# Hybrid mLSTM and gMLP step on eight cores: the late loads are issued in another order behind two counts, and the selecting matrix is cast three steps later

**Profile.** One profiled execution on the slowest core, in us unless ns is written; L12 is line 12 of the kernel. 1 busy time (PEld: TensorE's weight loads), 2 busy tenths in 40 slices (PEclk: granted clock), 3 DMA queues, 4 the chain that ended last, 5 costly groups with the idle time before them and its releaser, 6 DMA issues.

```text
span 847.1 us, 13169 instructions; the slowest of 8 cores (827.4 to 847.1 us)
## 1 busy us (share of the span) xinstructions
PE 814.8 (96%) x5050; PEld 730.4 (86%) x5050; DVE 397.8 (47%) x677; ACT 274.2 (32%) x403; POOL 74.2 (9%) x77
## 2 busy tenths in 40 slices
PE   3899999999999999999999999999979999999995
PEld 1499999998998888888888888887979999999995
DVE  2665857876741224232333233313334654666763
ACT  1265657567541013111211121111324233222242
POOL 1042614300000000000000000000020000000011
PEclk9788888888999999999999999999998999999997
DMA  8988766555661003100310024200476445235651
GB/s 258 334 299 243 225 203 189 163 175 154 192 182 66 1 0 100 50 1 1 90 39 22 1 74 151 100 1 8 131 229 202 152 128 151 75 107 171 187 164 53
DMA packets 29885, 107.39 MB, mean 127 GB/s; under 512 B 3544, under 2 KB 3800, under 8 KB 28544
## 3 DMA queue, kind: packets, MB, share of 16 engines
q1 hardware_dynamic: 26208, 90.44, 34.5%
q0 software_dynamic: 3328, 14.85, 5.6%
q10 hardware_dynamic: 288, 1.26, 0.6%
HBM read 97.22 MB, written 9.32 MB: 126 GB/s over the span
## 4 chain that ended last, share of the span: by engine, by line
PE 92%; DMA 4%; SPq 2%; DVE 1%; issue 1%; POOL 0%; POOLq 0%; DVEq 0%; ACT 0%; ACTq 0%
PE blk L907 36%; PE blk L952 33%; PE blk L923 6%; PE side L1034 5%; DMA mod_b<-w_mod 2%; PE side L1073 2%; SPq L489 1%; DMA bsr<-b_s 1%; PE side L1071 1%; PE side L1006 1%; PE side L1052 1%; PE blk L889 1%; DMA state_d<-run_state 1%; PE blk L877 1%; PE side L1093 1%
## 5 line engine op out<-in xcount | busy, mean ns | idle before, releaser
L907 PE MATMUL blk<-whi,hrem 128*128 128x512 f32 x896 | 283.1, 392 | 0.0
L907 PEld LDWEIGHTS blk<-whi,hrem 128*128 128x128 f32 x896 | 168.3, 188 | 37.7 <-issue 1.7
L952 PE MATMUL blk<-hown,whi 128*128 128x272 f32 (+1 forms) x848 | 180.8, 310 | 0.0
L907 PE MATMUL blk<-wlo,hrem 128*128 128x512 f32 x448 | 174.9, 390 | 0.0
L1266 DVE TENSOR_TENSOR wlo<-wlo_raw,whi 128x1024 fp32r<-128x1024 f32 x111 | 140.1, 1283 | 70.8 <-ACT whi L674 68.0
L952 PEld LDWEIGHTS blk<-hown,whi 128*128 128x128 f32 x848 | 148.3, 207 | 0.2
L952 PE MATMUL blk<-hown,wlo 128*128 128x272 f32 (+1 forms) x424 | 134.6, 318 | 0.0
L674 ACT ACTIVATE whi<-wlo_raw 128x1024 fp32r<-128x1024 f32 x111 | 114.3, 1051 | 61.0 <-DMA wlo_raw<-w_units 60.9
L1361 DVE SCALAR_TENSOR_TENSOR kslot<-blk,ew,kslot 128x256 fp32r<-128x256 f32 x56 | 27.1, 483 | 219.3 <-ACT vslot L725 219.3
L723 ACT ACTIVATE kslot<-blk,ew 128x256 fp32r<-128x256 f32 x56 | 26.6, 475 | 263.0 <-PE blk L907 247.9
L907 PEld LDWEIGHTS blk<-wlo,hrem 128*128 128x128 f32 x448 | 84.2, 188 | 17.2
(11 more groups left out here) (278 smaller groups left out, 980.2 us busy)
## 6 DMA issues: line engine op xcount, KB each, us to landing
wlo_raw<-w_units SPq DMA_DIRECT2D x111, 512.0 KB, 4.2
hrem_raw<-x_rem SPq DMA_DIRECT2D x14, 512.0 KB, 6.4
mod_a<-w_mod SPq DMA_DIRECT2D x12, 512.0 KB, 14.8
own_d<-stage SPq DMA_DIRECT2D x20, 272.0 KB, 4.8
wlo_end_raw<-w_units SPq DMA_DIRECT2D x9, 512.0 KB, 4.3
hrem_raw<-w_gate SPq DMA_DIRECT2D x4, 1024.0 KB, 6.1
run_state<-state POOLq DMA_DIRECT2D x4, 514.0 KB, 5.7
state_d<-run_state POOLq DMA_DIRECT2D x4, 514.0 KB, 4.2
```

The lines of the kernel that those rows point to most:

```text
L907: last = nc.tensor.matmul(b[:, c, :], hrem[l][:, 2 * s.g + c, K, :], w_part(r, n)[:, k * 512:(k + 1) * 512], start=(K == 0 and q == 0), st ...
L952: last = nc.tensor.matmul(b[:, f, 0:hi - lo], w_part(l, n)[:, k * DH + f * P:k * DH + (f + 1) * P], src[r][:, K, lo:hi], start=(K == 0 and ...
```

**Timings so far.**

| what | us |
|---|---|
| median of 3 runs (lowest, highest) | 832.8 (831.81, 921.15) |
| profiled execution, slowest core (span) | 847.1 (core 1, mean granted clock 0.949) |
| spans of cores 0 to 3 in it | 845.9, 847.1, 827.4, 829.6 |
| spans of cores 4 to 7 in it | 832.0, 831.2, 831.7, 828.6 |
| TensorE busy on core 1 | 814.8 (96% of the span) |
| VectorE, ScalarE, GpSimd busy | 397.8, 274.2, 74.2 |

**Reference program.**

```python
q, k, v, o, z_a, g_if, u, v_b, z_b, g_a, g_b = split_cols(h @ w_in)
h_a, Cn, nn_, mn = mlstm_bidir(heads(q) * (DH_A ** -0.5), heads(k), heads(v), if_pre, C0, n0, m0, n_chunks)
y_a = jax.nn.sigmoid(o) * h_a * jax.nn.silu(z_a)
y_b = u * spatial_gate(v_b, g_sgu, w_s, b_s, n_chunks) * jax.nn.silu(z_b)   # w_s: wsT, wsC; b_s: bsr; u*silu(z_b): uz
merged = jax.nn.sigmoid(g_a) * (y_a @ w_proj_a) + jax.nn.sigmoid(g_b) * (y_b @ w_proj_b)
return x + gate[:, None] * (merged @ w_out), Cn, nn_, mn
# inside a head: m_t = max(a, max(Dm)) is brought to all partitions with `select`, the causal mask is `tri` (trim)
```

**Patch.** The count "small" is split: "ws" (wsT, wsC) and "more" (bsr, sel_raw, trim). No late load is issued before `after(0)`. sel_raw and trim go behind `after(1)` with bsr, qT moves from `after(1)` to `after(2)`, Sh[0] from `after(2)` to `after(3)`, Sh[1] from `after(3)` to `after(4)`, behind GpSimd's power of vss. VectorE no longer waits at LATE+2; the cast of sel_raw to sel moves to LATE+5, behind the scaling of the mixing weights there. The wait of TensorE for the five loads is gone; its wait for the cast (cm_parts) stays.

```diff
--- before.py
+++ after.py
@@ -340,7 +340,7 @@
         s_loaded, s_init, s_made = [sem(f"s_loaded{s}") for s in range(2)], sem("s_init"), sem("s_made")
         s_stored = [sem(f"s_stored{s}") for s in range(2)]
         kT_made, v_made, vb_made = sem("kT_made"), sem("v_made"), sem("vb_made")
-        late_loaded = {n: sem(f"late_{n}") for n in ("small", "q", "o", "u", "gb", "xown")}
+        late_loaded = {n: sem(f"late_{n}") for n in ("ws", "more", "q", "o", "u", "gb", "xown")}
         ga_loaded = [sem(f"ga_loaded{s}") for s in range(2)]
         sh_loaded = [sem(f"sh_loaded{s}") for s in range(2)]
         z_sig, pb_made = sem("z_sig"), sem("pb_made")
@@ -607,21 +607,23 @@
                 def after(step):
 
                     pool.wait_ge(w_used, STEPS[LATE + step].units[-1] + 1)
-                small = late_loaded["small"]
-                for place, source in ((sel_raw[:, :, :], select), (wsT[:, :, :], ws_t), (wsC[:, :, :], ws_ctx), (trim[:, :, :], tri)):
-                    pool.dma_start(place, source).then_inc(small, 16)
                 after(0)
-                pool.dma_start(bsr[:, :, :], b_s).then_inc(small, 16)
+                for place, source in ((wsT[:, :, :], ws_t), (wsC[:, :, :], ws_ctx)):
+                    pool.dma_start(place, source).then_inc(late_loaded["ws"], 16)
                 pool.dma_start(uz[:, :, :], own_d[2]).then_inc(late_loaded["u"], 16)
                 after(1)
+                pool.dma_start(bsr[:, :, :], b_s).then_inc(late_loaded["more"], 16)
+                pool.dma_start(sel_raw[:, :, :], select).then_inc(late_loaded["more"], 16)
+                pool.dma_start(trim[:, :, :], tri).then_inc(late_loaded["more"], 16)
+                after(2)
                 pool.dma_start(qT[:, :, :], own_d[0]).then_inc(late_loaded["q"], 16)
-                after(2)
+                after(3)
                 pool.dma_start(Sh[0][:, :, :, :], state_d[0]).then_inc(sh_loaded[0], 16)
-                after(3)
-                pool.dma_start(Sh[1][:, :, :, :], state_d[1]).then_inc(sh_loaded[1], 16)
                 pool.wait_ge(vms_done, 1)
                 nc.gpsimd.tensor_tensor(vss[:, 1, :], vss[:, 1, :], neghalf[:, 0:1].broadcast_to([P, OWNC + 1]),
                                         ALU.pow).then_inc(vpow_done, 1)
+                after(4)
+                pool.dma_start(Sh[1][:, :, :, :], state_d[1]).then_inc(sh_loaded[1], 16)
                 after(5)
                 pool.dma_start(gateA[:, :, :], own_d[1]).then_inc(late_loaded["o"], 16)
                 after(7)
@@ -1041,7 +1043,6 @@
 
                         out = take(2)
                         if h == 0:
-                            pe.wait_ge(late_loaded["small"], 16 * 5)
                             pe.wait_ge(late_loaded["q"], 16)
                         pe.wait_ge(kT_made, h + 1)
                         pe.wait_ge(cm_parts, 1)
@@ -1568,7 +1569,7 @@
                         dve.wait_ge(g_made, 2 * h + 2)
                         dve.sem_inc(side_read[2], 1)
                         if h == 0:
-                            dve.wait_ge(late_loaded["small"], 16 * 5)
+                            dve.wait_ge(late_loaded["more"], 16 * 3)
 
                         for d in range(2):
                             for lo, hi, t in (((0, 2 * P, 0), (2 * P, 3 * P, P)), ((0, P, 0), (P, 3 * P, 0)))[d]:
@@ -1745,8 +1747,6 @@
                         state_add(STEPS[i - 2])
                     if i == LATE + 2:
                         own_maxima()
-                        dve.wait_ge(late_loaded["small"], 16 * 5)
-                        nc.vector.tensor_copy(sel[:, :, :], sel_raw[:, :, :]).then_inc(cm_parts, 1)
                     if i == LATE + 3:
                         own_stabilisers()
                     if i == LATE + 4:
@@ -1754,11 +1754,13 @@
                     if i == LATE + 5:
 
                         dve.wait_ge(vpow_done, 1)
-                        dve.wait_ge(late_loaded["small"], 16 * 5)
+                        dve.wait_ge(late_loaded["ws"], 16 * 2)
                         nc.vector.tensor_scalar(wss[:, :, 0:CTXO], wsC[:, :, :], vss[:, 1, OWNC:OWNC + 1], None, ALU.mult)
                         for c in range(OWNC):
                             last = nc.vector.tensor_scalar(wss[:, :, CTXO + c * P:CTXO + (c + 1) * P], wsT[:, :, :], vss[:, 1, c:c + 1], None, ALU.mult)
                         last.then_inc(ws_scaled, 1)
+                        dve.wait_ge(late_loaded["more"], 16 * 3)
+                        nc.vector.tensor_copy(sel[:, :, :], sel_raw[:, :, :]).then_inc(cm_parts, 1)
                     if i and STEPS[i - 1].kind == "pa":
                         merged_low(STEPS[i - 1])
                     for name, arg in HOOKS.get(i - 1, []):
```

**Estimate beforehand.** TensorE was taken to bound the kernel. Idle time plus slow matmuls made 5.5 us on core 5 and about 7.4 on a core like core 1, so about 6 us off 832.8: 826.8 us, 8 in 10 between 823.0 and 832.0.

**After the run.** Change in run time: -0.61%.

The kernel after takes 826.88 us (median of 4 runs, lowest 826.58) against 832.36 us for the kernel before on the same chip (median of 4, lowest 831.81). The medians are 5.5 us apart. The ratio is 0.9939, interval [0.9925, 0.9952]. (Either kernel has an execution above 900 us in which one die ran at a lower clock; the ratio leaves those out, and the medians without them are 831.92 and 826.82 us, 5.1 us apart.) The prediction said 826.8 us, 823.0 to 832.0.

The account below looks back on a forecast made before the run.

Parts of the forecast that it names:

- the idle time of TensorE ahead of the fourth vb step: Gap while TensorE waits for the low part of the weights: 5.0 us on core 1, about 2.6 us on core 5.
- the 72 matmuls behind it: Matmuls behind the gap, slowed by a fallen clock: 2.4 us too many on core 1, 2.9 us on core 5.
- the 832.8 us: Time of the kernel before from which the prediction took off about 6 us.
- about 4 MB of late loads: Loads asked for within a few microseconds around LATE+2, given as why the transfer of bsr took 10.62 us.
- 10 to 20 us of matmuls: Matmuls said to lie between the requests for ws, more and uz and their first reader.
- VectorE's wait: At LATE+2 VectorE waits 8.8 us for five small loads before splitting the next weights; the change takes this away.
- early enough: Moved loads come in time; qT and Sh[0] move by about 8.5 us, wanted some 45 us after the gap.
- The counter-case: Loads behind second and third vb step meet kT0's weights; 5 us stall reappears one step on, clock fallen: about 836 us.

**Why the prediction held, and which step of it was incomplete.**

**The time and its sum.** Forecast were 826.8 us and a gain of about 6 us; measured were 826.88 us and 5.5 us. The sum had two terms, and both came back with their size: the idle time of TensorE ahead of the fourth vb step (2.6 to 5.0 us by core) went to zero on all cores, and the 72 matmuls behind it went from 11.44 to 8.51 us on core 5, because the granted clock did not fall. That an idle time of TensorE is paid for a second time in slower matmuls was the term most easily left out, and on core 5 it is half of the gain (2.9 of 5.5 us; 1.8 to 2.9 us by core). That the time was met within 0.1 us is luck: the two terms add up to 4.4 to 7.8 us by core, the 832.8 us that the gain was taken off lay 0.4 us above the median measured later, and the gain came out 0.5 us smaller. Two readings of the prediction were loose. It had about 4 MB of late loads asked for within a few microseconds; the seven loads up to qT make 3.5 MB, asked for within 4 us, and the first state brings it to 4 MB some 6 us later. And it put 10 to 20 us of matmuls between the issue of the small loads and uz and their first readers; in the changed kernel these were asked for 28 to 33 us ahead.

**The cause as put: incomplete.** The prediction credited the whole gain to VectorE's wait, which stood ahead of the splits of the weights, and treated the later issue of the loads as something that must only do no harm ("early enough"). That step was wrong, and that the time held is luck as well, because the change happened to hold the other part too: the same two terms would have been forecast for the moved cast by itself. With only the cast of sel_raw and its wait moved behind the scaling of the mixing weights, and every load left in its old order, the kernel took 833.06 us against 832.68 us before, no gain. With the loads spread alone, the wait and the cast back at their old place, it took 837.78 us, 0.65% slower. The main cause of the measured 5.5 us is the two parts together: the moved cast closes the gap at the fourth vb step, and the later issue of qT and the two states keeps the same loss from coming back about 20 us later. With the cast moved and just these three big loads moved the kernel took 828.82 us (832.55 before); the change with just them put back took 833.25 us.

**How the loss comes back.** The core's DMA engines were 85 to 100% busy from 610 to 630 us with the cast moved alone, and from 620 to 630 us less so in the changed kernel (72 to 97%). When 1.1 MB of qT is asked for some 6 us earlier and the states some 9 us earlier, the weight units of the following steps land late: with the cast moved alone in 7.1 to 9.2 us on the six cores that idled, against 4.5 to 6.9 us in the changed kernel. ScalarE waits for each unit in program order, and the row sums of vb stand behind those casts; behind the sums come vss, GpSimd's power, the scaled mixing weights and the mixing matmuls. Counted from the last small matmul ahead of the fourth vb step (L1219; L1220 in the changed kernel), vss came after 17.1 to 19.1 us in the changed kernel and after 20.3 to 22.4 us on the six cores, and there TensorE idled 2.5 to 3.4 us. The Trainium skill, DMA: Bandwidth & Descriptors, section Issuing engines are not separate DMA queues, says that transfers started by different engines run on the same 16 DMA engines and interleave; the traces agree, since loads that GpSimd asks for made those of SyncE slower (6.9 us to 9.3 us on core 7 when only the big loads were put back).

**Why the row of before did not show it.** In the kernel before, the units were late too (ScalarE waited up to 8.3 us for one, and on every core 0.3 to 2.2 us for the last one ahead of the row sums), but TensorE was itself late by its gap and its slow matmuls, and so reached the mixing matmuls no earlier than the weights were ready. The first stall hid the second. This could have been seen ahead. On core 6 before (timeline: start us, us, engine, line, what) the last cast waited for its unit, vss was made at 639.71 us and TensorE began the mixing matmuls at 642.39 us, 2.7 us later:

```profile
634.83 1.06 ACT L674 ACTIVATE whi<-wlo_raw 128x1024 fp32r<-128x1024 f32 x1 [2.17 <-DMA wlo_raw<-w_units]
639.71 0.17 DVE L1781 TENSOR_SCALAR vss<-vss 128x3 f32<-128x3 f32 x1 [2.50 <-ACT wss L828]
642.39 0.37 PE L1090 MATMUL side<-wss,vb 128*128 128x16 f32 x2
```

Where TensorE waits for this chain (core 3 with the cast moved alone) the way from vss to the mixing matmuls takes 635.70 to 638.37, 2.7 us too. So there was no slack on core 6, none on core 3, and 1.0 to 1.8 us on the others (core 1: 653.7 to 657.9 us, so 1.5 us). Since the chain also waited for a landing, it could not simply move up with TensorE. Taking 2.6 to 5.0 us and the slow matmuls away upstream was therefore likely to expose it, unless the weights also landed earlier; with the cast moved alone it did on six of eight cores.

**The counter-case.** The prediction named as the strongest way to a slower time that loads behind the second and third vb step meet the weights of kT0, so that the stall comes back one step on with a fallen clock. The mechanism is real, but it belongs to the old order of the loads; in the new one 1.1 and 1.3 us of it were left on two cores, and the clock held there. And it sits at the mixing matmuls, by way of ScalarE's row sums, not at the blocks. The prediction thus attached it to the wrong arrangement, and its price was the whole gain.

**What stays open.** Whether the order of the five small loads and the two counts add anything: without them the ratio was 0.9952 [0.9935, 0.9969], with them 0.9939 [0.9925, 0.9952], and the intervals overlap. Which of qT and the two states matters most was not tried. Why two cores had almost no wait with the cast moved alone (their units landed in 5.3 and 5.7 us) is open too.

**What to carry to other kernels.**

When a stall of a busy engine is removed, ask which chain arrives next at that engine and how much slack it had while the stall was there; the gain is what is left after that chain, and if both stem from the same crowd of transfers, both must be dealt with. Issue big loads that are wanted late behind the small or urgent ones that share the DMA engines with them: qT and two states, asked for some 6 and 9 us earlier than in the changed kernel, when the first use of qT was still some 50 us away, cost the kernel 833.25 - 826.88 = 6.4 us. Give one count only to arrays that are first read at the same place, and put the wait where the first reader stands.

**What the runs showed of the hardware that was not expected.**

What the fall of the clock costs did not grow with the idle time of TensorE ahead of it. Over the seven profiles every gap of 2.4 to 9.9 us ahead of the fourth vb step or at the mixing matmuls had the clock at 0.50 behind it, and the slow matmuls cost 1.6 to 3.2 us in no order of length: two gaps of 3.4 us in one run, with sel_raw on a count of its own, cost 3.2 us on one core and 1.6 us on another, and gaps of 8.5 and 9.9 us cost 2.7 and 1.6 us (72 matmuls in 11.18 and 10.07 us against 8.51). A gap of 1.8 us cost 3.2 us (642.13 + 6.81 - 637.16 = 11.8 us against 8.6), yet another of 1.8 us, on another core of the same run, cost nothing more than itself, and so did those of 1.1 and 1.3 us in the changed kernel. Whether a gap this short costs the clock thus differed from core to core, and one core that loses it sets the time of the kernel. The Trainium skill, TensorE: Matmul & The Clock Gate, part 1, describes two levels of the clock, 1.2 and 2.4 GHz, set by how busy the engine has recently been; the traces agree, with a granted clock of 1.00 ahead of these gaps and 0.50 behind them.
